# Gelu projections of a decoder kernel on eight cores, split over a tile's two blocks

## The chip, the cores and the metric

The kernel runs as one program on the 8 cores of one Trainium2 chip (two dies of four cores). The metric is the device time in microseconds of the slowest core. Each core computes its own 2,432 prompt rows (19 blocks of 128, some of them a halo) and 128 sample rows; the cores exchange nothing.

## The reference

Two layers. Each has a mixer and a feed-forward part; the change touches the mixer only:

```
h = rmsnorm(x) * (1 + sc_a) + sh_a
q, k, v, zu, zv = split(h @ w_in)            # 8x64 | 2x64 | 2x64 | 512 | 512
q, k = rope(rmsnorm(q)), rope(rmsnorm(k))
a_out = sliding-window attention with sinks (softmax over two blocks of 128 keys)
u  = gelu(zu)
vg = layernorm(gelu(zv)) in 4 groups of 128
s_out = u * (tril(w_s) @ vg + b_s)           # causal, in chunks of 128
x = x + g_a * (concat(a_out, s_out) @ w_out)
```

After it comes the feed-forward part (up-projection, causal convolution of width 3, SiLU gate, down-projection, residual), which runs in three passes over the rows with the tensor engine almost without a pause.

## The kernel before, in words

The mixer of a layer works through blocks of 128 rows, paired into 10 tiles of two blocks (256 rows). There is no scheduler: `layer_flow` writes one list of steps, and each engine walks that list and issues the part of each step that is its own, in that order. So the place of a step in the list is its place in every engine's queue. Semaphores carry the data dependences.

For each block the list holds: the scores of the block against the keys before it and against its own keys (`sc` 0 and 1, TensorE at L630 into `ps_scores`, then an Exp on ScalarE, L924); the output projection of the tile before, in four parts (`wo` 0 to 3, L695, into `ps_ring`) with its residual addition on VectorE (`xadd`, L1125); the modulation weights (`ada`, 17-column matmuls at L494 into `ps_pv`, their weights loaded by GpSimd's queue); the q, k and v projection of the block two ahead (`qkv`, L494 into `ps_qkv`; ScalarE squares it, L933, and copies v, L939); the transposes of the next block's q and k (`tqk`, L606, copied out at L950); the values product (`pv`, L647, into `ps_pv`) and its normalisation on VectorE (`on`, L1087, L1088, L1092); the transposes of the attention output (`to`, L671, copied out by ScalarE at L959 as `mix`); and the spatial gate (`z`, L679 and L681; VectorE multiplies by u at L1113).

In the first block of a tile T, behind the values product, the list also holds the norm of the tile two ahead (`nrm`, TensorE 8 matmuls of 256 columns, ScalarE's Ln and Exp at L785 and L786) and the gelu projections of the next tile, which `gelus` returns as four steps: `zv` for each of its blocks (8 matmuls of 512 columns each, Gelu at L903) and `u` 0 and 1 (16 matmuls of 256 columns each, Gelu at L908). Between them stand two pairs of modulation steps `xr` and `h` (VectorE L1012, ScalarE L813) and the layer-norm statistics of the zv blocks (VectorE L1062, L1068). The second block of a tile has neither norm nor gelu projections.

Four things order the work around the change. The scores have one pair of PSUM banks, so `sc` 1 of a block waits until ScalarE's Exp has read `sc` 0. The results of `nrm`, `zv`, `u`, `tqk` and `wo` take turns in the two banks of `ps_ring`: `ring_free` makes each wait until the result two places ahead of it in the ring has been read. ScalarE holds one set of function tables: Ln and Exp share one, Gelu needs another, and Square, Copy and Identity (L798, L933, L959, L813) come with either; where an Exp or Ln follows a Gelu, or the reverse, an `ACT_TABLE_LOAD` stands in ScalarE's queue right ahead of it. And the copy `mix` of a first block is put behind the next block's first scores, while that of a second block comes ahead of them.

Of the kernel before, what the change touches and what calls it, by code (L numbers as in the profile page):

```python
# [88 lines left out]
def layer_flow(l):  # L89
    cols = list(range(l, 20))  # L90
    tiles = [Tile(l, i, cols[2 * i:2 * i + 2]) for i in range(10)]
    blks = [B for T in tiles for B in T.blks]

    def tile(i):
        return tiles[i] if 0 <= i < len(tiles) else None

    def modulate(T):
        return [("nrm", T, 0)] + [(k, T, j) for j in range(4) for k in ("xr", "h")]

    def gelus(T):  # L100
        return [("zv", B, 0) for B in T.full] + [("u", T, p) for p in range(2)]

    def stats(T):
        return [("lnst", B, 0) for B in T.full] + [("lnr", T, 0)]

    pairs_left = list(range(NPRE, NLATE) if l == 0 else range(NLATE, 48))

    def ada(n, B):
        out = []
        for j in pairs_left[:n]:  # L110
            out += [("ada", j, B)] + ([("mod", j // 4, 0)] if j % 4 == 3 else [])
        del pairs_left[:n]
        return out

    def norm(T):
        return [("sq", T, 0)] + modulate(T)

    opening = norm(tiles[0]) + (norm(tiles[1]) if l == 1 else [])
    steps = gelus(tiles[0]) + (norm(tiles[1]) if l == 0 else [])
    heads01 = [[("qkv", B, 0), ("ss", B, 0), ("qn", B, 0), ("rope", B, 0)] for B in blks[0:2]]  # L120
    if l == 1:
        steps = steps[:1] + heads01[0] + steps[1:] + heads01[1]
    else:
        steps += heads01[0] + heads01[1]
    steps += stats(tiles[0]) + [("xh", B, 0) for B in tiles[0].full] + [("tqk", blks[0], 0)]
    unmixed, unscaled = None, []
    for i, B in enumerate(blks):
        T, attn = B.T, not B.kv_only
        first, last = B is T.blks[0], B is T.blks[-1]
        before, after, after2 = tile(T.idx - 1), tile(T.idx + 1), tile(T.idx + 2)  # L130
        proj = blks[i + 2] if i + 2 < len(blks) else None
        pairs = [] if before is None else ([0, 1, 2, 3] if len(T.blks) == 1 else [2 * B.b, 2 * B.b + 1])
        h1, h2 = pairs[:len(pairs) // 2], pairs[len(pairs) // 2:]
        tail = len(blks) - 1 - i
        xs = [[(k, after2, j) for k in ("xr", "h")] if after2 else [] for j in range(4)]
        if i == 15:
            steps += [("kv", None, 0)]
        long = first and not last
        if first and T.idx > 0:
            steps += [("xh", X, 0) for X in T.full[1:]]  # L140
        steps += [("sc", B, 0)] if attn else []
        steps += [("mix", unmixed, 0)] if unmixed else []
        steps += unscaled
        unmixed, unscaled = None, []
        steps += [("wo", before, p) for p in h1]
        if tail == 0:
            steps += [("fx", 2, 0)]
        if last and after:
            steps += [("lnr", after, 0)]
        steps += [("mask", B, 0), ("sc", B, 1)] if attn else []  # L150
        steps += [("xadd", before, p) for p in h1]
        if tail == 1:
            steps += [("fq", None, 0)]
        if last and after:
            steps += [("xh", after.full[0], 0)]
        if first and after2:
            steps += [("sq", after2, 0)]
        if i == 1:
            steps += [("bias", l, 0), ("bias", l, 1)]
        if long:  # L160
            steps += [("wo", before, p) for p in h2]
        if l == 0 or i > 1:
            steps += ada(2 if l == 0 else 1, B)
        steps += [("qkv", proj, 0)] if proj else []
        steps += [("tqk", blks[i + 1], 0)] if i + 1 < len(blks) else []
        steps += [("mask", B, 1)] if attn else []
        if last:
            steps += xs[2]
        steps += [("pv", B, 0)] if attn else []
        if tail == 1:  # L170
            steps += [("fn", None, 0), ("fr", None, 0)]
        if tail == 0:
            steps += [("fx", 3, 0), ("ff", None, 0)]
        if B.samp:
            steps += [("up", 0, 0), ("ot", B, 0)]
        if long:
            steps += [("xadd", before, p) for p in h2]
        if first and after2:
            steps += [("nrm", after2, 0)]
        steps += [("ss", proj, 0)] if proj else []  # L180
        steps += [("on", B, 0)] if attn else []
        if B.samp:
            steps += [("fq", None, 1)]
        heads_on = [("qn", proj, 0), ("rope", proj, 0)] if proj else []
        if long:
            steps += heads_on
        else:
            steps += xs[3][:1] + [("wo", before, p) for p in h2]
            unscaled = xs[3][1:]
        if first and after:  # L190
            g, st = gelus(after), [("lnst", X, 0) for X in after.full]
            steps += g[0:1] + xs[0] + g[1:2] + st[0:1] + xs[1] + g[2:] + st[1:]
        if i == 0:
            steps += [("wst", l, 0)]
        steps += [("to", B, 0), ("z", B, 0)] if attn else []
        if long and attn:
            unmixed = B
        elif attn:
            steps += [("mix", B, 0)]
        if not long:  # L200
            steps += heads_on
        if not long:
            steps += [("xadd", before, p) for p in h2]
        if tail == 1:
            steps += [("fx", 0, 0), ("fx", 1, 0)]
    assert not pairs_left
    end = [[("wo", tiles[-1], p), ("xadd", tiles[-1], p)] for p in range(4)]
    steps += [("up", 1, 0), ("fn", None, 1), ("cv", 0, 0), ("fr", None, 1), ("fx", 0, 1), ("fx", 1, 1)] + end[0]
    steps += [("fx", 2, 1)] + end[1] + [("fx", 3, 1), ("fc", None, 1), ("cv", 1, 0)] + end[2] + end[3]
    return tiles, blks, opening, steps  # L210
# [54 lines left out]
def build_nc(values):  # L265
# [10 lines left out]
    with st:  # L276
# [171 lines left out]
        DVE_HALO, DVE_CONV, DVE_FX, POOL_ACT = sig("dve_halo"), sig("dve_conv"), sig("dve_ffn_x"), sig("pool_act")  # L448

        plans = [layer_flow(l) for l in range(2)]  # L450

        passes = [ffn_passes(l) for l in range(2)]
# [1162 lines left out]
```

## Time and profile before

| | us |
|---|---|
| median of 3 runs (lowest, highest) | 1712.91 (1712.73, 1713.31) |
| the profiled execution, its own time | 1708.13 |
| its span on core 2, the slowest | 1706.6 |
| spans of the eight cores | 1699.3 to 1706.6 |
| TensorE busy | 1565.9 (92%) |
| VectorE busy | 1118.7 (66%) |
| ScalarE busy | 988.8 (58%) |
| GpSimd busy | 709.1 (42%) |
| TensorE busy from 200 to 300 us (layer 0, mixer) | 95.30 of 100 |
| TensorE busy from 1000 to 1100 us (layer 1, mixer) | 96.99 of 100 |

The profile is of one execution, on the core that took longest. A row of the timeline gives the start, the time from the first instruction's start to the last one's end, the engine, the line and the operation, the count of merged instructions, and in brackets how long the engine idled before it and what ended that. Starts of consecutive rows overlap by a little, since the ends of pipelined instructions are later than the next one's start. The mixer of layer 0 lies at about 60 to 370 us of the span, that of layer 1 at about 920 to 1175 us.

### The profile page before, as it was taken

The numbers are of one execution on the slowest core, as the hardware profiler recorded it, in microseconds if no ns is written. First come the engines' busy times: TensorE is split into PE (matmuls) and PEld (weight loads), VectorE is DVE, ScalarE is ACT, GpSimd is POOL, SyncE is SP. The second block draws the span as 40 slices with busy tenths as digits, with TensorE's granted clock in tenths as the row PEclk, the third lists the DMA queues.
The fourth block names the chain that finished last, engine by engine and source line by source line (L and its number), as shares of the span: only waits on it lengthen the run. The fifth ranks groups of instructions, "written<-read, shape, count | busy, mean of one in ns | idle before, by whom it ended". The sixth has DMA issues, their size and how long they took to land.

```text
span 1706.6 us, 32720 instructions; the slowest of 8 cores (1699.3 to 1706.6 us)
## 1 busy us (share of the span) xinstructions
PE 1565.9 (92%) x11518; PEld 994.9 (58%) x11572; DVE 1118.7 (66%) x2227; ACT 988.8 (58%) x1794; POOL 709.1 (42%) x957
## 2 busy tenths in 40 slices
PE   1479999879999999999988899998999999999998
PEld 1256666655555555555555566665566666656665
DVE  0156666759962997479923676685997389738962
ACT  2367776656661666257715677755766266627750
POOL 3166766615430444034413566662444044304430
PEclk9689999989999999999999899998999999999999
DMA  9976852609662766347495132023686398739726
GB/s 173 210 127 103 133 90 52 82 19 160 107 108 52 117 111 110 72 74 129 84 179 95 33 50 39 14 29 72 115 130 113 68 178 129 111 63 177 132 60 136
DMA packets 70557, 172.23 MB, mean 101 GB/s; under 512 B 12992, under 2 KB 35904, under 8 KB 69376
## 3 DMA queue, kind: packets, MB, share of 16 engines
q0 software_dynamic: 55664, 146.26, 53.1%
q1 hardware_dynamic: 14736, 23.89, 4.9%
q8 instruction: 98, 1.61, 0.4%
q14 instruction: 59, 0.48, 0.1%
HBM read 301.47 MB, written 11.49 MB: 183 GB/s over the span
## 4 chain that ended last, share of the span: by engine, by line
PE 78%; DMA 6%; DVE 5%; ACT 4%; issue 4%; POOL 2%; another core or an unknown queue 0%; DVEq 0%; ACTq 0%; POOLq 0%; SPq 0%
PE ps_qkv L494 20%; PE ps_ring L494 20%; PE ps_pv L753 18%; PE ps_scores L494 13%; PE ps_ring L695 4%; DMA sb_OV<-w_in_u 3%; DMA sb_OV<-w_ada 1%; DMA sb_OV<-w_ffn_out 1%; ACT sb_OV L857 1%; PE ps_pv L494 1%; PE ps_scores L630 1%; DVE sb_OV L1164 1%; ACT sb_OV L924 1%; ACT sb_OV L933 1%; DVE sb_OV L1092 1%
## 5 line engine op out<-in xcount | busy, mean ns | idle before, releaser
L1378 POOL TENSOR_TENSOR sb_OV<-sb_OV 128x368 bf16<-128x368 f32 (+2 forms) x264 | 260.6, 988 | 516.0 <-ACT sb_OV L887 430.3
L494 PE MATMUL ps_ring<-sb_OV 128*128 128x370 bf16 (+5 forms) x2294 | 370.2, 316 | 18.9 <-DMA sb_OV<-w_in_u 8.5
L494 PE MATMUL ps_qkv<-sb_OV 128*128 128x370 bf16 (+4 forms) x2012 | 355.6, 331 | 18.5 <-DVE sb_OV L1101 6.8
L753 PE MATMUL ps_pv<-sb_OV 128*128 128x368 bf16 (+2 forms) x2112 | 344.2, 325 | 12.1 <-DVE sb_XT L1210 7.3
L494 PEld LDWEIGHTS ps_ring<-sb_OV 128*128 128x128 bf16 x2312 | 222.5, 98 | 151.8 <-issue 24.9
L753 PEld LDWEIGHTS ps_pv<-sb_OV 128*128 128x128 bf16 x2112 | 206.6, 98 | 147.0 <-issue 16.3
L494 PEld LDWEIGHTS ps_qkv<-sb_OV 128*128 128x128 bf16 x2048 | 200.9, 99 | 154.7 <-issue 29.0
L494 PE MATMUL ps_scores<-sb_OV 128*128 128x370 bf16 (+2 forms) x1408 | 241.5, 324 | 0.0
L494 PEld LDWEIGHTS ps_scores<-sb_OV 128*128 128x128 bf16 x1408 | 137.4, 98 | 89.5
L882 ACT ACTIVATE sb_OV<-ps_qkv,sb_small 128x368 f32<-128x368 f32 (+2 forms) x180 | 119.7, 666 | 102.6 <-PE ps_qkv L494 102.6
L882 ACT ACTIVATE sb_OV<-ps_ring,sb_small 128x368 f32<-128x368 f32 (+2 forms) x172 | 114.2, 666 | 104.0 <-PE ps_ring L494 104.0
L1210 DVE SCALAR_TENSOR_TENSOR sb_XT<-ps_pv,sb_MOD,sb_XT 128x368 f32<-128x368 f32 (+2 forms) x80 | 48.5, 611 | 185.0 <-PE ps_pv L753 185.0
L695 PE MATMUL ps_ring<-sb_OV 128*128 128x256 bf16 (+1 forms) x1280 | 147.9, 269 | 5.9 <-DVE sb_XT L1133 4.4
L882 ACT ACTIVATE sb_OV<-ps_scores,sb_small 128x368 f32<-128x368 f32 (+2 forms) x176 | 116.6, 666 | 60.0 <-PE ps_scores L494 55.0
L887 ACT ACTIVATE sb_OV<-sb_OV 128x368 f32<-128x368 f32 (+2 forms) x264 | 133.9, 510 | 0.1
L695 PEld LDWEIGHTS ps_ring<-sb_OV 128*128 128x128 bf16 x1280 | 114.1, 100 | 34.0 <-issue 22.8
L1183 DVE SCALAR_TENSOR_TENSOR sb_OV<-ps_qkv,sb_small,sb_OV 128x368 f32<-128x368 f32 (+2 forms) x180 | 109.6, 609 | 10.5 <-ACT sb_OV L882 7.4
L1185 DVE SCALAR_TENSOR_TENSOR sb_OV<-ps_qkv,sb_small,sb_OV 128x368 f32<-128x368 f32 (+2 forms) x180 | 110.2, 612 | 6.4
L1341 POOL TENSOR_TENSOR sb_OV<-sb_OV 128x640 f32<-128x640 f32 (+1 forms) x39 | 63.5, 1629 | 121.8 <-DVE sb_OV L1101 121.8
L813 ACT ACTIVATE sb_OV<-sb_OV,sb_MOD 128x256 bf16<-128x256 f32 (+1 forms) x152 | 80.7, 588 | 56.6 <-DVE sb_OV L1012 34.1
L1183 DVE SCALAR_TENSOR_TENSOR sb_OV<-ps_scores,sb_small,sb_OV 128x368 f32<-128x368 f32 (+2 forms) x176 | 107.2, 609 | 9.3 <-ACT sb_OV L882 6.0
L1183 DVE SCALAR_TENSOR_TENSOR sb_OV<-ps_ring,sb_small,sb_OV 128x368 f32<-128x368 f32 (+2 forms) x172 | 104.8, 609 | 12.2 <-ACT sb_OV L882 9.1
(144 smaller groups left out, 1884.1 us busy)
## 6 DMA issues: line engine op xcount, KB each, us to landing
sb_OV<-w_ffn_in POOLq DMA_DIRECT2D x132, 512.0 KB, 6.5
sb_OV<-w_ffn_out POOLq DMA_DIRECT2D x48, 704.0 KB, 9.4
sb_OV<-w_ada POOLq DMA_DIRECT2D x35, 512.0 KB, 9.4
sb_XT<-xT SPq DMA_DIRECT2D x7, 1024.0 KB, 7.9
sb_XT<-w_ada POOLq DMA_DIRECT2D x13, 512.0 KB, 8.7
yT<-sb_XT SPq DMA_DIRECT2D x2, 2944.0 KB, 14.9
sb_OV<-w_out POOLq DMA_DIRECT2D x2, 2048.0 KB, 40.6
sb_XT<-xT POOLq DMA_DIRECT2D x3, 1024.0 KB, 37.8
```

The costliest lines, as they stand in the source:

```text
L494: ins = e.matmul(out, a, b, start=i == 0, stop=i == len(pairs) - 1)
L630: ins = e.matmul(S[:, kv, :], keys[r, 4, :], q[r, 0:4, :], start=True, stop=True)
L695: ins = e.matmul(bank_of(kind, X, arg)[:, c * N:c * N + N], WOUT[:, k, f0:f0 + 128], mixT[T.par][:, k, T.lo:T.W], start=k == 0, stop=k == 7)
L753: ins = e.matmul(PS[4 + u % 2][:, 0:B.OW], WD[n % NWD][:, f, :], actT[:, f, o:o + B.OW], start=f == 0, stop=f == NF - 1)
L813: ins = e.activation(hA[T.par][:, k, 0:T.pw], tmp[j % 2][:, c, 0:T.pw], AF.Identity, bias=MOD[T.l][:, k, 0:1], scale=MOD[T.l][:, 8 + k, 0:1])
L882: e.activation(conv[half][A.turn(v) % NCV][:, 0:B.OW], ps[:, 2:B.N], AF.Identity, bias=conv_bT[:, l, j:j + 1], scale=conv_wT[:, l, 2, j:j ...
L887: e.activation(cg, cg, AF.Silu)._wait_ge(*DVE_CONV.at((A.n, w, 0, 0))).then_inc(*ACT_SILU.up((A.n, w)))
L1183: e.scalar_tensor_tensor(dst, ps[:, 1:B.N - 1], conv_wT[:, A.l, 1, j:j + 1], dst, ALU.mult, ALU.add)._wait_ge(*ACT_CONV.at((A.n, v, half)) ...
L1185: e.scalar_tensor_tensor(dst, ps[:, 0:B.N - 2], conv_wT[:, A.l, 0, j:j + 1], dst, ALU.mult, ALU.add)._wait_ge(*DVE_CONV.at((A.n, v, half, ...
L1210: e.scalar_tensor_tensor(xs, yb[:, 0:B.W], MOD[l][:, 40 + m, 0:1], xs, ALU.mult, ALU.add)._wait_ge(*PE_DOWN.at((A.n, u))).then_inc(*DVE_FX ...
L1341: e.tensor_tensor(qkn[:, c0:640], qkn[:, c0:640], gqk[:, c0:640], ALU.mult)._wait_ge(*DVE_QN.at(B.n)).then_inc(*POOL_ROPE.up((B.n, "g")))
L1378: e.tensor_tensor(actT[:, f, o:o + B.OW], conv[0][i][:, 0:B.OW], conv[1][i][:, 0:B.OW], ALU.mult)._wait_ge(*ACT_SILU.at((A.n, v))).then_in ...
```

## The change

For the tiles T = 1 to 7 of each layer (14 in all) the two `u` steps of the next tile leave the first block of T and go into its second block, right behind its values product and its normalisation, ahead of `xr` 3 and `wo` 3. The `zv` steps, the norm and the modulation steps stay. Nothing is added or removed.

```diff
-    unmixed, unscaled = None, []
+    unmixed, unscaled, late_u = None, [], []
...
         else:
-            steps += xs[3][:1] + [("wo", before, p) for p in h2]
+            steps += late_u + xs[3][:1] + [("wo", before, p) for p in h2]
+            late_u = []
             unscaled = xs[3][1:]
         if first and after:
             g, st = gelus(after), [("lnst", X, 0) for X in after.full]
+            n = len(after.full)
+            late_u = g[n:]
+            if not last and 1 < after.idx < 9:
+                g = g[:n]
+            else:
+                late_u = []
             steps += g[0:1] + xs[0] + g[1:2] + st[0:1] + xs[1] + g[2:] + st[1:]
```

The change adds seven lines ahead of the engines' code, so every line after them has a number higher by 7 in the changed kernel.

TensorE, end of the first block of tile 6 of layer 0 and start of its second, before (`nrm`, `zv` x2, `u` x2, `to`, `z`, `sc` 0, `wo` 2, `sc` 1):

```order
L494 MATMUL ps_ring<-sb_OV,sb_ones 128x256 x8
L494 MATMUL ps_ring<-sb_OV 128x512 x16
L494 MATMUL ps_ring<-sb_OV 128x256 x32
L671 MATMUL ps_pv<-sb_idb,sb_OV 128x128 x4
L679 MATMUL ps_pv<-sb_OV 128x512
L681 MATMUL ps_pv<-sb_OV 128x128 x4
L630 MATMUL ps_scores<-sb_OV 128x512 x2
L695 MATMUL ps_ring<-sb_OV 128x256 x16
L630 MATMUL ps_scores<-sb_OV 128x512 x2
```

and now:

```order
L501 MATMUL ps_ring<-sb_OV,sb_ones 128x256 x8
L501 MATMUL ps_ring<-sb_OV 128x512 x16
L678 MATMUL ps_pv<-sb_idb,sb_OV 128x128 x4
L686 MATMUL ps_pv<-sb_OV 128x512
L688 MATMUL ps_pv<-sb_OV 128x128 x4
L637 MATMUL ps_scores<-sb_OV 128x512 x2
L702 MATMUL ps_ring<-sb_OV 128x256 x16
L637 MATMUL ps_scores<-sb_OV 128x512 x2
```

The 32 matmuls of `u` no longer stand between the `zv` matmuls and the transposes of the attention output.

TensorE, end of the second block of the same tile, before (`pv`, `wo` 3, `to`, `z`, the next block's `sc` 0):

```order
L647 MATMUL ps_pv<-sb_OV 128x65 x16
L695 MATMUL ps_ring<-sb_OV 128x256 x16
L671 MATMUL ps_pv<-sb_idb,sb_OV 128x128 x4
L679 MATMUL ps_pv<-sb_OV 128x512
L681 MATMUL ps_pv<-sb_OV 128x128 x4
L630 MATMUL ps_scores<-sb_OV 128x512 x2
```

and now:

```order
L654 MATMUL ps_pv<-sb_OV 128x65 x16
L501 MATMUL ps_ring<-sb_OV 128x256 x32
L702 MATMUL ps_ring<-sb_OV 128x256 x16
L678 MATMUL ps_pv<-sb_idb,sb_OV 128x128 x4
L686 MATMUL ps_pv<-sb_OV 128x512
L688 MATMUL ps_pv<-sb_OV 128x128 x4
L637 MATMUL ps_scores<-sb_OV 128x512 x2
```

They stand behind the values product instead, ahead of `wo` 3.

ScalarE, second block of a tile (here tile 1 of layer 0), before (Ln and Exp of the head norms, `mix`, the next block's Exp of `sc` 0, `h` 3, Exp of `sc` 1):

```order
L943 ACTIVATE sb_OV<-sb_OV 128x10
L944 ACTIVATE sb_OV<-sb_OV 128x10
L959 ACTIVATE sb_OV<-ps_pv 128x4x128
L924 ACTIVATE sb_OV<-ps_scores 128x1024
L813 ACTIVATE sb_OV<-sb_OV,sb_MOD 128x256 x2
L924 ACTIVATE sb_OV<-ps_scores 128x1024
```

and now:

```order
L950 ACTIVATE sb_OV<-sb_OV 128x10
L951 ACTIVATE sb_OV<-sb_OV 128x10
L915 ACTIVATE sb_OV<-ps_ring 128x512 x2
L966 ACTIVATE sb_OV<-ps_pv 128x4x128
L931 ACTIVATE sb_OV<-ps_scores 128x1024
L820 ACTIVATE sb_OV<-sb_OV,sb_MOD 128x256 x2
L931 ACTIVATE sb_OV<-ps_scores 128x1024
```

The two Gelus of `u` (L915 now) stand between two functions of the Exp and Ln tables; in the first block the two Gelus of `zv` stay behind the same functions.

## Rows read from the trace of the kernel before

**Rows 1.** The page, busy time of each engine.
```profile
PE 1565.9 (92%) x11518; PEld 994.9 (58%) x11572; DVE 1118.7 (66%) x2227; ACT 988.8 (58%) x1794; POOL 709.1 (42%) x957
```
**Rows 2.** Timeline of PE, core 2, first blocks of two tiles of layer 1.
```profile
1043.34 0.65 PE L647 MATMUL ps_pv<-sb_OV 128*128 128x65 bf16 x16
...
1070.39 0.65 PE L647 MATMUL ps_pv<-sb_OV 128*128 128x65 bf16 x16
1071.92 7.11 PE L494 MATMUL ps_ring<-sb_OV 128*128 128x512 bf16 x47
1078.87 0.39 PE L671 MATMUL ps_pv<-sb_idb,sb_OV 128*128 128x128 bf16 x4
...
1079.83 0.39 PE L630 MATMUL ps_scores<-sb_OV 64*128 64x512 bf16 x2
1080.15 1.92 PE L695 MATMUL ps_ring<-sb_OV 128*128 128x256 bf16 x16
1082.25 0.39 PE L630 MATMUL ps_scores<-sb_OV 64*128 64x512 bf16 x2 [0.18 <-issue]
```
**Rows 3.** Timeline of ACT, core 2, the same block.
```profile
1072.91 0.21 ACT L944 ACTIVATE sb_OV<-sb_OV 128x10 f32<-128x10 f32 x1
1073.14 1.28 ACT L903 ACT_TABLE_LOAD   x1
1074.43 0.60 ACT L903 ACTIVATE sb_OV<-ps_ring 128x512 f32<-128x512 f32 x1
...
1078.23 0.57 ACT L908 ACTIVATE sb_OV<-ps_ring 128x512 bf16<-128x512 f32 x1
...
1079.68 1.28 ACT L924 ACT_TABLE_LOAD   x1
1080.97 1.02 ACT L924 ACTIVATE sb_OV<-ps_scores 128x1024 bf16<-128x1024 f32 x1
```
**Rows 4.** Timeline of PE, core 2, second block of the tile before it.
```profile
1058.94 0.65 PE L647 MATMUL ps_pv<-sb_OV 128*128 128x65 bf16 x16
1059.43 1.91 PE L695 MATMUL ps_ring<-sb_OV 128*128 128x256 bf16 x16
1061.60 0.38 PE L671 MATMUL ps_pv<-sb_idb,sb_OV 128*128 128x128 bf16 x4 [0.26 <-DVE sb_OV L1092]
...
1065.03 0.39 PE L630 MATMUL ps_scores<-sb_OV 64*128 64x512 bf16 x2
```
**Rows 5.** Timeline of ACT, core 2, the same second block.
```profile
1061.43 0.21 ACT L944 ACTIVATE sb_OV<-sb_OV 128x10 f32<-128x10 f32 x1
1062.02 0.60 ACT L959 ACTIVATE sb_OV<-ps_pv 128x512 bf16<-128x512 bf16 x1 [0.37 <-PE ps_pv L671]
```
**Rows 6.** Waits between engines from 120 to 285 us, core 2.
```profile
PE ps_pv L494 <- DMA sb_XT<-w_ada: 1.3, 1, 1.3
...
PE ps_pv L494 <- DMA sb_OV<-w_ada: 0.7, 1, 0.7
```
**Rows 7.** Timeline of PE, other tiles of layer 0, core 2.
```profile
137.74 0.38 PE L671 MATMUL ps_pv<-sb_idb,sb_OV 128*128 128x128 bf16 x4 [1.12 <-DVE sb_OV L1092]
...
301.18 0.39 PE L630 MATMUL ps_scores<-sb_OV 64*128 64x512 bf16 x2 [1.02 <-ACT sb_OV L924]
```
**Rows 8.** One stretch on core 0, then core 5: busy time, PEclk, DMA share.
```profile
107.00:115.00 8.00, 5.70 (x100) 4.18 (x98) 5.80 (x12) 7.10 (x13) 2.51 (x2) 1.00 0.44 60
...
107.00:115.00 8.00, 5.97 (x59) 3.95 (x57) 5.77 (x9) 5.99 (x12) 1.97 (x2) 0.69 0.65 100
```
**Rows 9.** Timeline of PE in that stretch, core 0.
```profile
109.72 0.38 PE L671 MATMUL ps_pv<-sb_idb,sb_OV 128*128 128x128 bf16 x4 [2.01 <-DVE sb_OV L1092]
...
113.74 0.55 PE L494 MATMUL ps_pv<-sb_scT,sb_OV 128*128 128x17 bf16 x16
```
**Rows 10.** Timeline of PE in that stretch, core 5.
```profile
109.84 0.43 PE L671 MATMUL ps_pv<-sb_idb,sb_OV 128*128 128x128 bf16 x4 [2.01 <-DVE sb_OV L1092]
...
115.92 0.25 PE L494 MATMUL ps_pv<-sb_scT,sb_OV 128*128 128x17 bf16 x2
```

## The prediction

> **What bounds the kernel now.** I read the page's busy times first, then the timeline of TensorE through the mixer of both layers, then ScalarE's beside it. TensorE is busy 92% of the span [rows 1], and in the steady tiles it hardly stops: in a first block the only pause is the 0.18 us ahead of the second scores [rows 2], in a second block the 0.26 us ahead of the transposes of the attention output [rows 4]. So the mixer is bound by TensorE's own work. But in the first block ScalarE runs level with it. The Exp of the first scores ends at 1080.97 + 1.02 = 1081.99 [rows 3], and the second scores start at 1082.25 [rows 2], 0.26 us later. The page calls that pause "issue", but tile 7 of layer 0 shows what it is: there the same matmul waited 1.02 us, and its releaser is that Exp [rows 7]. The place is balanced, and the change takes TensorE work out of it.
>
> **First block: what leaves.** Let P be the start of the values product, 1070.39. The row of `zv` and `u` holds 16 matmuls of 512 columns and 32 of 256 (one record is missing), equal halves of the 6.95 us from 1071.92 to 1078.87 [rows 2]. Without `u`, TensorE is 3.45 us earlier at the transposes, and could start the second scores at about P + 8.2 (before: P + 11.86, of which 0.18 was a pause).
>
> ScalarE doesn't follow. Behind the head norms' Exp it loads the Gelu table (1.28), runs the two Gelus of `zv` and two `h` steps, then the Gelus of `u`, loads the Exp table (1.28) and runs the Exp of the first scores. Of that the change removes only the Gelus of `u`, with the wait between them: from 1078.23 to 1079.68, 1.45 us [rows 3]. The Exp then ends at P + 10.15 and the second scores start at P + 10.41. TensorE's pause becomes 2.2 us. **The cost is 3.45 - 1.45 = 2.0 us a tile.** Nothing else in TensorE's queue can pass that matmul; behind it stand the modulation matmuls, `qkv`, `tqk` and the values product, none with slack of its own. VectorE's mask and the head norms hang on the same Exp and shift with it.
>
> **Second block: what arrives.** Let Q be 1058.94. TensorE does `u` from Q + 0.49 to Q + 3.94 and is ready for `wo` 3. That takes the ring bank of `u` 0 and needs its Gelu. ScalarE is free after the head norms at 1061.43 + 0.21 = Q + 2.70 [rows 5]; then a table load that wasn't there before, 1.28, and a Gelu of 0.57 to 0.60, end at Q + 4.58; with the same 0.26 `wo` 3 starts at Q + 4.84. That is a pause of 0.9 us, in place of the 0.26 ahead of the transposes [rows 4], which now lie behind more work than VectorE needs. **Net 0.6 us.**
>
> Then the copy `mix` starts 0.42 after the transposes (1062.02 against 1061.60) and takes 0.60 [rows 4, 5]. Behind it comes the second new load, 1.28, and the Exp, 1.02 [rows 3]: the second scores of the next block start no earlier than 0.42 + 0.60 + 1.28 + 1.02 + 0.26 = 3.58 us after the transposes. Before it was 1065.03 - 1061.60 = 3.43 [rows 4]. **Net 0.15 us.** These pass the Exp table to the first block as before; there ScalarE had an idle stretch ahead of `qkv` that takes up what is left.
>
> On the table load, the row has a Gelu 1.29 us after the load starts, and the load starts 0.02 us after the Exp ahead of it ends [rows 3]; I charge 1.28. The Trainium skill (ScalarE: Activation LUTs, What ACT_TABLE_LOAD costs) adds a drain of some 1.38 us to each switch. By it each of the two new loads of a tile would cost 2.66, and as an estimate from that page the sum would be 2 x 14 x 1.38 = 39 us higher. The rows don't show the drain.
>
> **The other edits.** The bank of `wo` 2 now follows `zv` 0, read before TensorE comes to it; `u` 0 follows `wo` 2 and `u` 1 the transposes, both long read; `wo` 0 of the next tile follows the second `u`, whose Gelu ends at Q + 5.2: no cost. VectorE's product with u is tiles later. GpSimd and the DMA queues keep their order: the rotary steps end ahead of the longer second block's transposes, and each modulation weight has more time to land, which takes back the two waits of layer 0 at most, 1.3 + 0.7 = 2.0 us [rows 6]. In tile 1 of each layer `wo` 3 is half as long, and the pause removed is 1.12, not 0.26 [rows 7]: 0.86 less, twice.
>
> **Sum of the waits.** 14 x (2.0 + 0.6 + 0.15) = 38.5; less 1.7 for the two tiles 1; less 2.0 for DMA: 34.8, say 35 us. The bounds: the second block's 0.75 could be nothing, if the Gelus or the load come earlier than I think (24 to 25 us in all); for an upper end both terms could be 0.3 larger (43 us).
>
> **TensorE's clock.** The trace of before has no pause of 2.2 us in these tiles. The nearest row is the pause of 2.01 us early in layer 0. After it core 0 kept the granted clock (1.00 over 107 to 115 us) and core 5 fell to the lower level, 1.2 of 2.4 GHz (mean 0.69) [rows 8], and I found the fall there on 4 of the 8 cores. On core 0 the stretch from the transposes to the modulation matmuls took 113.74 - 109.72 = 4.02 us, on core 5 115.92 - 109.84 = 6.08 [rows 9, 10]: up to 2.06 us for a fall, less where the lower level ends on light work. Each place so costs between nothing and 2.06. I take half of the 14 places at 1.5 us, 10 us: the pause is a bit longer than the one in the row, but stands between a dense `wo` and, after the 17-column matmuls, a dense `qkv`.
>
> **Forecast:** 35 + 10 = 45 us slower. The profiled execution has 1708.13, so about 1753 for such a one; the median of the runs is 1712.9, so 1758.
>
> **Rivals.**
> 1. *The clock never falls* (at most two places): the waits alone, 1748. For it: four cores kept the clock after 2.01 us. Chance 0.17.
> 2. *It falls at nearly every place:* 35 + 14 x 1.8 = 60, 1773. For it: tile 1's pause is near 3.0 us (its `wo` 2 is shorter), and a slower TensorE on any core counts. Chance 0.10.
> 3. *The second block is free*, the load running in ScalarE's wait for the transposes: 14 x 2.0 - 3.7 = 24, with few falls 1737 to 1742. Against it: `wo` 3 stands ahead of the transposes. Chance 0.07.
> 4. *Faster:* moving `u` covers the waits for VectorE ahead of the transposes, 14 x 0.26 + 1.7, and the DMA's 2.0, and nothing takes their place: 7 us, 1706. It decides at the second scores: their Exp would have to end by P + 7.9, and ScalarE's chain of rows puts it at P + 10.15. It needs 2.2 us of ScalarE work in the first block that I count and that doesn't hold the chain. Chance 0.04.
> 5. *Nothing to be measured*, 4 and these waits cancelling: 1713. Chance 0.02.
> 6. *Each switch of tables costs more than its row*, as a stall behind the two new loads. By rows the Gelu that follows a load starts at once, so they give it nothing beyond the upper end of 43 us, 1766 with the clock's 10; by the Trainium skill's drain (ScalarE: Activation LUTs, What ACT_TABLE_LOAD costs), an estimate, it would be near 1797. Chance 0.02.
>
> The forecast's own case (three to eleven falls, 1749 to 1766) has the rest, 0.58.
>
> **Numbers.** About 0.2% (3.4 us) is what a measurement of this kernel can tell from no change. Faster 0.04 (rival 4), same 0.02 (rival 5), slower 0.94. The range runs from rival 3's upper part to just under rival 2's value: 1740 to 1771.
>
> **What would show it.** In the changed trace: 28 more table loads, 36 us more on ScalarE; a pause near 2.2 us, released by the Exp, ahead of the second scores of the second blocks of tiles 1 to 7; one near 0.9 us released by the late Gelu ahead of `wo` 3; no pause ahead of the transposes; the period of a steady tile of layer 1 up from 27.05 (1043.34 to 1070.39 of the values products, [rows 2]) by 2.75 us, or some 4 with a fall; a mean granted clock about 0.01 lower. The feed-forward passes should take what they took. If the second scores start within 9 us of P, the first term is wrong, and with it the forecast.

## The result and the profile after

The changed kernel took 1760.28 us in the profiled execution and 1763.61 in another, against 1712.73 to 1713.31 before (other executions of it were disturbed and are left out, here and below). The ratio is 1.0284 [1.0264, 1.0303]: 48.6 us slower, at 1761.8. The forecast was 45 us slower, 1758.

The page of the slowest core, busy times first, then the shares of the chain that ended last:

```profile
PE 1586.0 (90%) x11520; PEld 1002.0 (57%) x11572; DVE 1115.9 (63%) x2227; ACT 1023.4 (58%) x1822; POOL 707.8 (40%) x957
...
PE 75%; ACT 9%; DVE 5%; DMA 5%; issue 4%; POOL 1%; another core or an unknown queue 0%; ACTq 0%; DVEq 0%; POOLq 0%
```

Against [rows 1] ScalarE has 28 instructions and 34.6 us more: 28 table loads of 1.283 us, 35.9 us. In the chain ScalarE's share went from 4% to 9% and TensorE's from 78% to 75%. The waits of TensorE, core 2, largest first (total, times, longest):

```profile
PE ps_scores L637 <- ACT sb_OV L931: 49.7, 31, 4.5
...
PE ps_ring L702 <- ACT sb_OV L915: 8.6, 14, 0.8
```

In the same view of the kernel before, core 2:

```profile
PE ps_scores L630 <- ACT sb_OV L924: 15.8, 8, 4.3
...
PE ps_pv L671 <- DVE sb_OV L1092: 10.1, 17, 2.0
```

So 33.9 us of new waits of the scores on the Exp of the scores ahead of them, and 14 new waits of `wo` 3 on the Gelu of `u` 0, one for each tile that was moved. The waits of the transposes on VectorE, 10.1 us before, no longer stand among the large ones, and the two DMA waits of [rows 6] are gone.

Where the first sits is seen in TensorE's timeline, core 2, in the steady tiles of layer 1. It starts in the second block of a tile, ahead of its second scores (1058.78). Then come the first block of the next tile, with its second scores (1074.14) and its values product (1079.51), and the second scores of its second block (1090.02):

```profile
1054.54 1.92 PE L702 MATMUL ps_ring<-sb_OV 128*128 128x256 bf16 x16
1058.78 0.39 PE L637 MATMUL ps_scores<-sb_OV 64*128 64x512 bf16 x2 [2.32 <-ACT sb_OV L931]
1059.16 0.57 PE L501 MATMUL ps_pv<-sb_scT,sb_OV 128*128 128x17 bf16 x16
1059.71 4.20 PE L501 MATMUL ps_qkv<-sb_OV 128*128 128x512 bf16 x16
1063.75 0.44 PE L613 MATMUL ps_ring<-sb_idb,sb_OV 128*128 128x128 bf16 x5
1064.03 0.65 PE L654 MATMUL ps_pv<-sb_OV 128*128 128x65 bf16 x16
1064.52 3.66 PE L501 MATMUL ps_ring<-sb_OV 128*128 128x256 bf16 x32
1068.79 1.91 PE L702 MATMUL ps_ring<-sb_OV 128*128 128x256 bf16 x16 [0.61 <-ACT sb_OV L915]
1070.53 0.39 PE L678 MATMUL ps_pv<-sb_idb,sb_OV 128*128 128x128 bf16 x4
...
1074.14 0.39 PE L637 MATMUL ps_scores<-sb_OV 64*128 64x512 bf16 x2 [0.23 <-ACT sb_OV L931]
...
1079.51 0.65 PE L654 MATMUL ps_pv<-sb_OV 128*128 128x65 bf16 x16
1081.04 3.61 PE L501 MATMUL ps_ring<-sb_OV 128*128 128x512 bf16 x16
1084.49 0.39 PE L678 MATMUL ps_pv<-sb_idb,sb_OV 128*128 128x128 bf16 x4
...
1090.02 0.61 PE L637 MATMUL ps_scores<-sb_OV 64*128 64x512 bf16 x2 [2.33 <-ACT sb_OV L931]
```

The pause ahead of a second block's second scores, 0.18 us before [rows 2], is 2.32 and 2.33, and is called the long pause below; the one ahead of `wo` 3 is 0.61; the one ahead of the transposes [rows 4] is gone. ScalarE's timeline shows what TensorE waits for, first behind the values product of 1064.03, then ahead of the scores at 1090.02:

```profile
1066.52 0.21 ACT L951 ACTIVATE sb_OV<-sb_OV 128x10 f32<-128x10 f32 x1
1066.75 1.28 ACT L915 ACT_TABLE_LOAD   x1
1068.04 1.09 ACT L915 ACTIVATE sb_OV<-ps_ring 128x512 bf16<-128x512 f32 x2
1070.95 0.60 ACT L966 ACTIVATE sb_OV<-ps_pv 128x512 bf16<-128x512 bf16 x1 [1.82 <-PE ps_pv L678]
1071.57 1.28 ACT L931 ACT_TABLE_LOAD   x1
1072.86 1.02 ACT L931 ACTIVATE sb_OV<-ps_scores 128x1024 bf16<-128x1024 f32 x1
...
1086.34 1.09 ACT L820 ACTIVATE sb_OV<-sb_OV,sb_MOD 128x256 bf16<-128x256 f32 x2 [0.72 <-DVE sb_OV L1019]
1087.45 1.28 ACT L931 ACT_TABLE_LOAD   x1
1088.74 1.02 ACT L931 ACTIVATE sb_OV<-ps_scores 128x1024 bf16<-128x1024 f32 x1
```

The two new loads of a tile are those at 1066.75 and 1071.57. Behind a load the next function starts 0.01 us after its end, as before [rows 3]. The load of 1071.57 makes no use of the idle 1.82 us ahead of `mix`: it stands behind `mix`, right ahead of the function that needs it. And in the first block nothing is left between the last `h` step and the load: the Exp ends at 1089.76, and the scores follow it by 0.26.

### The profile page after: what moved, and what is told of

It reads as the page before. It is cut to its first block, busy times and chain, and to the rows that moved or that the text cites. A ratio compares the mean times of both kernels' runs of the same rounds, so it can differ in the third digit from the quotient of the medians.

```text
span 1758.7 us, 32750 instructions; the slowest of 8 cores (1750.8 to 1758.7 us)
## 1 busy us (share of the span) xinstructions
PE 1586.0 (90%) x11520; PEld 1002.0 (57%) x11572; DVE 1115.9 (63%) x2227; ACT 1023.4 (58%) x1822; POOL 707.8 (40%) x957
## 4 chain that ended last, share of the span: by engine, by line
PE 75%; ACT 9%; DVE 5%; DMA 5%; issue 4%; POOL 1%; another core or an unknown queue 0%; ACTq 0%; DVEq 0%; POOLq 0%
PE ps_qkv L501 21%; PE ps_pv L760 17%; PE ps_ring L501 14%; PE ps_scores L501 13%; PE ps_ring L702 6%; DMA sb_OV<-w_in_u 3%; ACT sb_OV L820 1%; PE ps_pv L501 1%; PE ps_scores L637 1%; DMA sb_OV<-w_ffn_out 1%; ACT L931 1%; ACT sb_OV L931 1%; ACT L910 1%; ACT L915 1%; ACT sb_OV L864 1%
## 5 line engine op out<-in xcount | busy, mean ns | idle before, releaser
L501 PE MATMUL ps_qkv<-sb_OV 128*128 128x370 bf16 (+4 forms) x2014 | 372.9, 341 | 19.3 <-DVE sb_OV L1108 6.8
L501 PEld LDWEIGHTS ps_qkv<-sb_OV 128*128 128x128 bf16 x2048 | 205.9, 102 | 167.5 <-issue 50.0
L1217 DVE SCALAR_TENSOR_TENSOR sb_XT<-ps_pv,sb_MOD,sb_XT 128x368 f32<-128x368 f32 (+2 forms) x80 | 48.6, 612 | 184.0 <-PE ps_pv L760 184.0
```

The lines of the kernel that those rows point to most:

```text
L501: ins = e.matmul(out, a, b, start=i == 0, stop=i == len(pairs) - 1)
L1217: e.scalar_tensor_tensor(xs, yb[:, 0:B.W], MOD[l][:, 40 + m, 0:1], xs, ALU.mult, ALU.add)._wait_ge(*PE_DOWN.at((A.n, u))).then_inc(*DVE_FX ...
```

## The experiments

All ratios are to the kernel before on the same chip (about 1710 us on those), with 95% intervals.

**Half of the move.** Only `u` 1 goes behind the second block's values product; `u` 0 stays in the first block.

```diff
-            late_u = g[n:]
+            late_u = g[n + 1:]
             if not last and 1 < after.idx < 9:
-                g = g[:n]
+                g = g[:n + 1]
```

> Only the second u step (16 of its 32 matmuls, one of its two Gelus) goes behind the second block's values product; the first stays. Theory (the Exp of the first scores, held by ScalarE's chain and its table loads, sets the pause; the granted clock falls only behind the long pauses): in the first block 1.7 us of TensorE work leaves and about 0.7 us of ScalarE's chain, so the pause ahead of the second scores is 0.2 + 1.0 = about 1.2 us; in the second block no ring result waits for the late Gelu (wo 3 takes the bank of the transposes), but both new table loads are still there, and mix comes late by 0.2, so 0.3 us; together 1.3 a tile, 18 us, no falls of the clock: about 1729 to 1733. Rival (the cost is the two extra table loads, 28 x 1.28 = 36 us whatever is moved): 1749 or more. Rival (cost in proportion to the work moved): half of 47, 1737.

Measured: 1.0080 [1.0064, 1.0096], 13.7 us slower, below the 16 to 20 expected. The period of a steady tile is 27.72 us (1041.29 to 1069.01 of the values products), 0.67 above the 27.05 of before, where 1.3 had been expected. TensorE's timeline, core 2, second scores of a first block, then of the second block behind it:

```profile
1048.98 0.39 PE L637 MATMUL ps_scores<-sb_OV 64*128 64x512 bf16 x2 [0.34 <-ACT sb_OV L931]
...
1065.34 0.39 PE L637 MATMUL ps_scores<-sb_OV 64*128 64x512 bf16 x2 [1.06 <-ACT sb_OV L931]
```

The 28 table loads are all still there, with half of the matmuls moved, and the long pause is about half, 1.06. The clock hardly falls any more (medians of the dies 0.976 and 0.975; 0.977 and 0.979 before the change). So the cost isn't set by the loads alone. It isn't in proportion to the work moved either: half of the work costs 0.67 us a tile, all of it 2.61 with the clock held (below).

**The late Gelu without its table.** The late `u` steps of tiles 2 to 8 apply Identity instead of Gelu, so that the second block has neither new load; the matmuls stand where the change put them. This kernel leaves out the gelu of these tiles' `u`.

```diff
-... AF.Gelu_apprx_tanh)._wait_ge(
+... AF.Identity if 1 < T.idx < 9 else AF.Gelu_apprx_tanh)._wait_ge(
```

> The changed kernel with Identity in place of the Gelu in the 14 late u steps of each part, so that they need no table (the u of those tiles is then not a gelu; all else is computed). Theory: the two new table loads of a tile lie in the second block only, worth the 0.6 us pause ahead of wo 3 and the 0.2 us ahead of the next block's second scores; the first block's pause of 2.3 us stays, and the falls of the clock with it. So 10 to 13 us less than the changed kernel: 1747 to 1751. Rival (the loads are the whole cost): back at 1713 or below.

Measured: 1.0236 [1.0202, 1.0270] (1746.2, 1747.3, 1748.6 and 1758.0), where 1747 to 1751 had been expected. The wait of `wo` 3 has left the list of TensorE's waits; what stays, core 2:

```profile
PE ps_scores L637 <- ACT sb_OV L931: 46.8, 17, 4.5
```

The long pause is there still:

```profile
1047.01 0.39 PE L637 MATMUL ps_scores<-sb_OV 64*128 64x512 bf16 x2 [2.33 <-ACT sb_OV L931]
```

So 28 loads with all that they delay are worth about 8 us of the 48.6, by the two intervals something between 2 and 15, and they aren't the main cost. They may be worth a little more than it seems: on cores 0 to 3 the clock fell at 11 or 12 of the 13 places of the long pause here, against 8 or 9 in the changed kernel, and that took 3 to 4 us of the gain away. The Trainium skill (ScalarE: Activation LUTs, What ACT_TABLE_LOAD costs) puts a drain of about 1.38 us on each switch; by it these loads would be worth some 39 us more, an estimate from that page, than by the row's 1.28. The rows of this case show no such drain (0.02 us ahead of a load in [rows 3], 0.01 behind it above), and taking the loads away gave 8 us in all, some 12 with the clock's part.

**TensorE kept at work in the pause.** Eighteen matmuls of 256 columns, whose result nobody reads, stand ahead of the second scores of the second blocks.

```diff
+                        if kb == 1 and B is B.T.blks[-1] and 0 < B.T.idx < 8:
+                            nb = blks[blks.index(B) + 1].n
+                            e.wait_ge(*DVE_QN.at(nb))
+                            e.wait_ge(*ACT_V.at(nb))
+                            for _ in range(18):
+                                e.matmul(QK[:, 0, 0:256], WOUT[:, 0, 0:128], WOUT[:, 0, 0:256], start=True, stop=True)
```

> The changed kernel with 18 matmuls of 256 columns (1.9 us, written to a bank that the next q, k and v projection overwrites, never read) in the pause ahead of the second scores of the 14 second blocks. Theory: the Exp sets the time of the second scores, so the filler costs nothing itself, and the granted clock no longer falls there; what is gained is the falls, 9 to 10 of 14 places at 1.5 us, 13 us: 1745 to 1749, mean granted clock back at 0.977 or more. Rival (the clock's falls cost nothing on the path, the waits alone are the 47 us): unchanged, 1760, or up to 27 us more if the pause isn't one that the filler fits into.

Measured: 1.0213 [1.0194, 1.0231], 1745.4 to 1746.9. TensorE, core 2, a tile of layer 1:

```profile
1069.92 2.13 PE L623 MATMUL ps_qkv<-sb_OV 128*128 128x256 bf16 x18
1072.41 0.39 PE L643 MATMUL ps_scores<-sb_OV 64*128 64x512 bf16 x2 [0.36 <-ACT sb_OV L937]
...
1073.20 2.76 PE L501 MATMUL ps_qkv<-sb_OV 128*128 128x512 bf16 x16
```

and the Exp for which these scores wait, on ScalarE:

```profile
1071.13 1.02 ACT L937 ACTIVATE sb_OV<-ps_scores 128x1024 bf16<-128x1024 f32 x1
```

The scores start 0.26 us behind the end of their Exp, as without the filling, and `qkv` behind them takes 2.76 us where it took 4.20 after the idle pause. The granted clock is back at 0.976 and 0.978 (medians of the dies; 0.977 and 0.979 before the change, 0.968 and 0.970 with it). So of the 2.84% the waits are 2.13% and the clock 0.71%, 12 us, by the two intervals between 7 and 17. With the clock held the period of a steady tile is 29.66 us (1061.89 to 1091.55 of the values products), 2.61 above the 27.05 of before.

**No switch of tables.** Every Gelu of the kernel before becomes Identity; then the same in the changed kernel. Both leave out the gelus of the mixer.

```diff
-AF.Gelu_apprx_tanh
+AF.Identity
```

> The kernel before with Identity in place of every Gelu (u and the gate's values are then not gelus), so that ScalarE never leaves the Exp and Ln tables in the mixer. Theory: TensorE bounds it anyway; only the 0.18 us pause of the first blocks, the 1.0 us of the tiles 1 and 7 and part of the layers' openings go: 5 to 10 us less than the kernel before. It is the base for the next one.

> The changed kernel with the same Identity in place of every Gelu. Theory: without the loads the Exp of the first scores ends 2.6 us earlier in the first block, so the pause of 2.3 us is gone, as are both waits in the second block and the falls of the clock; the same move of u is then free or a little better than not moving it (it covers the 0.26 us ahead of the transposes): 2 to 6 us below the kernel before without Gelus. Rival (the cost is in moving TensorE's work or in the ring's turns, not in the tables): 30 to 48 us above it.

Measured: 0.9921 [0.9904, 0.9939] without the change, 13.5 us faster where 5 to 10 had been expected, and 0.9940 [0.9925, 0.9955] with it. Without table loads the move costs 0.19%, 3 us (1693.8 to 1697.1 without the change, 1697.1 to 1700.3 with it), where the change itself costs 48.6. It was expected to gain 2 to 6, and that was wrong, though in a steady tile it does gain: the period is 26.58 against 26.71. The 3 us are in tiles that aren't steady. Changed kernel without Gelu, TensorE, core 2 (tile 7 of layer 0, and tile 7 of layer 1):

```profile
294.45 0.39 PE L637 MATMUL ps_scores<-sb_OV 64*128 64x512 bf16 x2 [3.07 <-ACT sb_OV L931]
...
1125.76 0.72 PE L654 MATMUL ps_pv<-sb_OV 128*128 128x65 bf16 x16 [1.99 <-DVE sb_OV L1087]
```

In both the tile two ahead is the one of the sample rows, which has more work on VectorE. In layer 0 ScalarE's last `h` step waits 3.44 us for that work, and the Exp stands behind it; in layer 1 VectorE comes late to the mask. In layer 0 the second scores start 11.26 us after the values product, 12.58 without the change; 3.45 us of TensorE work has left, so 2.1 are lost. In layer 1 it is 13.48 from the first block's values product to the second's, against 14.83: 2.1 too.

**Both `wo` ahead.** In the second blocks of tiles 1 to 7 both `wo` steps stand ahead of the second scores.

```diff
         h1, h2 = pairs[:len(pairs) // 2], pairs[len(pairs) // 2:]
+        if B is T.blks[-1] and 0 < T.idx < 8:
+            h1, h2 = pairs, []
```

> The changed kernel with both output-projection steps of a second block ahead of its second scores (wo 3 moves up from behind the late u). Theory: TensorE has 1.75 us of work more while it would wait for the Exp, so the pause of 2.3 falls to about 0.6, and none is ahead of wo 3; the clock no longer falls. Against that the transposes now come earlier than ScalarE is done with the late Gelus, so mix, the table load and the Exp of the next block hold its second scores by about 0.8 to 1.0 us in place of 0.2. Sum a tile: 2.75 + 1.0 (clock) - 1.7 - 0.6 - 1.0 + 0.7 = about 1.2, 16 us: 1725 to 1733. Rival (the pause is not set by the Exp but by the work moved as such, or VectorE's residual additions hold the values product): 1750 or more.

Measured: 1.0145 [1.0077, 1.0213], a wide interval (1723.2, 1726.2, 1742.9), with 1725 to 1733 expected. TensorE, core 2, second scores of a second block:

```profile
1056.33 0.39 PE L639 MATMUL ps_scores<-sb_OV 64*128 64x512 bf16 x2 [0.58 <-ACT sb_OV L933]
```

The pause is 0.58 us there, and 0.43 ahead of those of the first block (0.51 ahead of its `wo`). 1.9 us of TensorE work fills the long pause, and most of that comes off the total.

**One `h` step out of ScalarE's chain.** The second `h` step of the first block goes behind the next block's first Exp and `mix`, where ScalarE is idle: in the changed kernel, in that with both `wo` ahead, in the one with half of the move, and in the kernel before.

```diff
-            steps += g[0:1] + xs[0] + g[1:2] + st[0:1] + xs[1] + g[2:] + st[1:]
+            k = 2
+            if not last and 1 < after.idx < 9:
+                k, unscaled = 1, xs[1][1:]
+            steps += g[0:1] + xs[0] + g[1:2] + st[0:1] + xs[1][:k] + g[2:] + st[1:]
```

> The changed kernel with h 1 (two ScalarE operations, 1.1 us, and the 0.7 us for which ScalarE waits ahead of them for VectorE) moved from ahead of the Exp of the first scores to behind it and mix. Theory: that Exp comes 1.8 us earlier, the pause ahead of the second scores falls from 2.3 to about 0.5 us and the clock falls in few places; the second block's part (0.6 + 0.2) stays: 14 x 1.2 = 17 us above the kernel before, less 2 to 4 for what u covers: 1724 to 1732. Rival (another engine holds the second scores, or mask and values product are late now): 1740 or more.

> The same with both output-projection steps of the second blocks ahead of their second scores. Theory: no pause is left in the first block's handover (0.6 was left with both steps moved alone); the second block keeps about 0.5 ahead of wo 0 and 0.4 ahead of the second scores, in place of 0.26: 14 x 0.7 = 10 us above the kernel before, 1718 to 1723, and 6 to 9 below the one without the late h 1. If instead VectorE, which now has both residual additions ahead of its second mask, holds the values product, it is no better than 1725.

> The kernel before with h 1 behind the Exp of the first scores. Theory: in the kernel before that Exp holds the second scores by 0.18 us in a steady tile and by about 1.0 in tiles 1 of each layer and tile 7 of layer 0; these go: 11 x 0.18 + 3.0 = 5 us at most less, 1706 to 1711 where the kernel before has 1710 to 1713. If the additional ScalarE work between the two Exps holds the values product, it is 0 to 10 us slower.

> Only the second u step late (as in the half move), and h 1 behind the Exp of the first scores. Theory: the half move left a pause of 1.06 us in the first block, which the late h 1 (1.8 us of ScalarE's chain) takes away, and 0.34 us in the second, in place of the 0.18 and 0.26 of the kernel before. So 13 us below the half move, and within 4 us of the kernel before: 1704 to 1713. Rival (what is left of the half move's cost is in the second block's loads or in the clock): 1716 or more.

Measured, in that order:

| kernel | ratio to before | us over before |
|---|---|---|
| changed, `h` 1 late | 1.0075 [1.0060, 1.0090] | +12.8 |
| changed, `h` 1 late, both `wo` ahead | 1.0000 [0.9989, 1.0011] | 0.0 |
| before, `h` 1 late | 0.9995 [0.9982, 1.0008] | -0.9 |
| half of the move, `h` 1 late | 0.9977 [0.9966, 0.9987] | -3.9 |

In the changed kernel an `h` step of 1.09 us moved off ScalarE's chain, with the 0.72 us for which it waited for VectorE, takes the pause from 2.33 to 0.50; 36 of the 48.6 us go with it, the clock's part among them (1724 to 1732 had been expected, and the median is 1722.0). TensorE, core 2:

```profile
1055.94 0.39 PE L640 MATMUL ps_scores<-sb_OV 64*128 64x512 bf16 x2 [0.50 <-ACT sb_OV L934]
...
1064.43 1.91 PE L705 MATMUL ps_ring<-sb_OV 128*128 128x256 bf16 x16 [0.62 <-ACT sb_OV L918]
```

With both `wo` ahead as well the long pause is gone, the steady period is 27.04 (27.05 before the change) and the total is that of the kernel before, 1709.6; 1718 to 1723 had been expected. In the kernel before the same edit does nothing. There ScalarE, core 2, then waits for the matmuls of `u`, and the Exp comes no earlier:

```profile
1066.40 0.60 ACT L911 ACTIVATE sb_OV<-ps_ring 128x512 bf16<-128x512 f32 x1 [0.83 <-PE ps_ring L497]
...
1068.14 0.60 ACT L911 ACTIVATE sb_OV<-ps_ring 128x512 bf16<-128x512 f32 x1 [1.15 <-PE ps_ring L497]
1068.76 1.28 ACT L927 ACT_TABLE_LOAD   x1
1070.05 1.02 ACT L927 ACTIVATE sb_OV<-ps_scores 128x1024 bf16<-128x1024 f32 x1
```

With half of the move both chains get shorter, and the long pause is 0.18 again (first line; the second is the next first block):

```profile
1048.76 0.39 PE L640 MATMUL ps_scores<-sb_OV 64*128 64x512 bf16 x2 [0.18 <-issue]
...
1060.27 0.39 PE L640 MATMUL ps_scores<-sb_OV 64*128 64x512 bf16 x2 [0.49 <-ACT sb_OV L934]
```

That version, at 1704.1 to 1708.8, is slightly faster than both kernels. It still has the 28 loads. The period of its steady tile is 26.93 to 26.99 us against 27.05, which makes about 1 of the 3.9 us; where the rest is stays open.

## Why the prediction came out as it did

**First block, 2.0 us a tile:** measured 2.1. The second scores start 10.51 us after the values product (10.41 forecast, 11.87 before). The 0.1 is in ScalarE's chain, which lost 1.36 us with the Gelus of `u` and not 1.45. The half move, whose pause is half as long, and the late `h` step, which takes all but 0.50 of the pause away, show that the pause is TensorE out-running this chain.

**Second block, `wo` 3, 0.6:** measured 0.39. The load and the Gelu came where they were forecast (`wo` 3 at Q + 4.76, forecast 4.84), but the transposes then stood 1.74 us behind `wo` 3 and not 1.91: I took its row's length for the distance, and the next instruction starts ahead of the modelled end. The pause itself is 0.61, not 0.9, as the matmuls of `u` ended later behind the values product than I put them.

**`mix`, load and Exp, 0.15:** measured 0.18 (3.61 us from the transposes to the second scores, 3.43 before). The three terms come to 2.67 a tile against 2.75, and the kernel with the matmuls in the pause, whose clock is undisturbed, gives 2.61 and 36 us in all, where I had 35.

**The 14 places:** the chain that I took as the same in every tile isn't. On core 2 the pause is 2.32 or 2.33 at eight places, 3.18 and 3.36 in the two tiles 1, 2.60 and 2.80 at two more, 4.51 in tile 7 of layer 0, and in tile 7 of layer 1 it didn't come. There the tile two ahead is the one of the sample rows, whose `h` steps give ScalarE nothing, and the chain is shorter. TensorE waits at another matmul instead, for VectorE's mask:

```profile
1184.68 0.64 PE L654 MATMUL ps_pv<-sb_OV 128*128 128x65 bf16 x16 [1.74 <-DVE sb_OV L1087]
```

From the first block's values product (1171.20) to this one it is 13.48 us, and it was 15.09 with the 3.45 of `u` inside, so 1.8 us are lost here as well, by a wait that I hadn't seen. In tile 7 of layer 0 ScalarE's last `h` step waits 3.34 us for VectorE, which works on the sample rows. It did so before the change (3.33), when the second scores and `wo` had pauses of 1.02 and 0.90 already; the tile loses 2.5. That the two lie around the 2.0 of the sum is luck, and it hid the miss.

**The clock, 10 us:** the count was off. It fell at 72 of the 104 places (13 on each of 8 cores), 8 to 10 a core, and not at half. A fall costs 1.5 us in the tile above, as I took it, and 1.1 to 1.6 at most places. From the second scores to the values product it is 5.25 us there, and 3.73 in a tile without a fall:

```profile
1121.04 0.39 PE L637 MATMUL ps_scores<-sb_OV 64*128 64x512 bf16 x2 [2.33 <-ACT sb_OV L931]
1121.42 0.55 PE L501 MATMUL ps_pv<-sb_scT,sb_OV 128*128 128x17 bf16 x16
1121.89 2.76 PE L501 MATMUL ps_qkv<-sb_OV 128*128 128x512 bf16 x16
1124.77 0.65 PE L654 MATMUL ps_pv<-sb_OV 128*128 128x65 bf16 x16
```

That makes 13 to 14 us by the count and 12 by the filled pause. TensorE's busy time, which counts only the time within matmuls, says somewhat less: on core 7, with all 11,572 matmuls in both traces, it is 1571.4 us before and 1580.8 now. The clock's 2 to 4 us above the forecast's 10, with 1 of the waits, make up what the result is above the forecast. The windows of the same core say it by the granted clock (the third number from the end), over three of these places, the last without a fall:

```profile
1057.00:1063.00 6.00, 4.22 (x28) 1.89 (x29) 2.86 (x6) 3.22 (x6) 2.71 (x4) 0.72 0.02 4
1088.00:1094.00 6.00, 3.98 (x27) 1.74 (x28) 3.44 (x9) 3.58 (x6) 2.61 (x5) 0.72 0.00 0
1119.00:1125.00 6.00, 3.96 (x47) 2.70 (x48) 2.98 (x7) 3.91 (x7) 2.62 (x5) 1.00 0.01 1
```

**What else was forecast:** the two DMA waits went, but over the whole span core 2 waits for modulation weights as long as before (25.3 us against 25.6), so no gain of 2.0 shows. The credit for the tiles 1 wasn't measured apart. No pause is left ahead of the transposes, the mean granted clock is 0.009 lower, and the feed-forward stayed as it was: its group of output matmuls has the same mean, 325 ns before and 324 after, on core 2.

```profile
L760 PE MATMUL ps_pv<-sb_OV 128*128 128x368 bf16 (+2 forms) x2112 | 342.5, 324 | 12.4 <-DVE sb_XT L1217 7.3 <-DMA sb_OV<-w_ffn_out 5.1
```

**The rivals.** Nothing points to a cost of the switches beyond the loads' rows (rival 6): taking both loads out of the second block gave 8 us, 15 at most by the intervals. The second block wasn't free (3), and the clock neither stayed (1) nor fell nearly everywhere (2). Rival 4 names what decides, and the late `h` step with half of the move shows that it can: where ScalarE's chain in the first block is shortened too, that kernel is 3.9 us faster than the one before, which neither edit is by itself.

**Open.** Why the clock falls after one pause of 2.33 us and not after another of the same length on the same core stays open. The length of the pause doesn't decide it alone: after 2.33 us in tile 2 of layer 0 it fell on all eight cores, in tiles 3 to 6 of that layer (2.3 to 2.6 us) at 9 of 32 places, and in tiles 3 to 6 of layer 1 (2.3 us) at 23 of 32. It also stays open why `h` 1 late with both `wo` ahead gained more than expected.

## What to carry to other kernels

In this kernel, work moved out of a stretch helps only as far as every engine's chain through that stretch gets shorter; here TensorE lost 3.45 us of work before a matmul, ScalarE's chain to the same matmul 1.4, and the difference became idle time. Where two engines end level at a wait, price a move against the second chain first, and move a piece of that one too, or nothing. A function moved between others of another table brought a load on either side, 1.28 us each; the one behind `mix` didn't start in the 1.82 us for which ScalarE stood idle ahead of `mix`.

## What the runs showed that was not expected

- In the kernel before, the `h` step on ScalarE was not what set the second scores: with it moved away the matmul started at the same 11.87 us after the values product (1059.46 to 1071.33), with the same 0.18 us pause. Matmuls of `u`, their Gelu, the load and the Exp then form a chain of the same length through TensorE. Two chains end there within what the trace can tell.
- Pauses of 2.3 us and more in the middle of dense matmuls cost the clock at 72 of 104 places, mostly 1.1 to 1.6 us each. Matmuls put into the pause for 2.1 us kept it, without delaying the waiting scores.
- Taking every Gelu out of the kernel before removes 42 table loads of 1.283 us from core 2, 53.9 us of ScalarE, and gains only 0.79% [0.61, 0.96], 13.5 us.
